# A two-layer mixture-of-experts block: index copy, first result tile, ScalarE table and last stores moved

**Trace summary.** The page is one execution under the profiler, slowest core; times in us unless marked ns, Lnnn a source line. Parts: engine busy times, 40 slices in busy tenths (PEclk is TensorE's granted clock), DMA queues, the critical chain, the costliest instruction groups (busy, mean ns, idle before and its releaser), DMA issues.

```text
span 1886.7 us, 26710 instructions
## 1 busy us (share of the span) xinstructions
PE 1644.7 (87%) x9796; PEld 960.7 (51%) x9797; DVE 681.7 (36%) x1679; ACT 308.3 (16%) x694; POOL 225.7 (12%) x358
## 2 busy tenths in 40 slices
PE   5999999989879999999795999999969979777772
PEld 3554446744546556665353444675546546444441
DVE  2094646652542122222122677563531111111112
ACT  4111126631200000000000401552200000000000
POOL 0000010000012122222121000000012111111111
PEclk9999999999879999999998999999979999999997
DMA  9349136011469999899998603100469999999994
GB/s 384 159 203 399 75 153 275 2 68 66 167 251 426 426 426 425 338 426 425 426 426 335 257 0 164 60 1 34 184 265 426 426 425 426 425 426 426 426 419 180
DMA packets 54392, 530.67 MB, mean 281 GB/s; under 512 B 11960, under 2 KB 12632, under 8 KB 24896
## 3 DMA queue, kind: packets, MB, share of 16 engines
q1 hardware_dynamic: 36608, 490.18, 62.0%
q0 software_dynamic: 15008, 29.24, 4.1%
q10 hardware_dynamic: 2720, 10.49, 1.5%
HBM read 520.87 MB, written 26.28 MB: 290 GB/s over the span
## 4 chain that ended last, share of the span: by engine, by line
PE 61%; DMA 28%; DVE 6%; ACT 2%; issue 1%; ACTq 0%; SPq 0%; POOL 0%; POOLq 0%; DVEq 0%
DMA ring<-in_e_down_dram 26%; PE ps L798 22%; PE ps L578 9%; PE ps L610 7%; PE ps L749 7%; PE ps L528 2%; PE ps L657 2%; PE ps L672 2%; PE ps L688 2%; PE ps L660 2%; DMA r<-y_dram 1%; PE ps L786 1%; PE ps L732 1%; PE ps L550 1%; PE ps L828 1%
## 5 line engine op out<-in xcount | busy, mean ns | idle before, releaser
L798 PE MATMUL ps<-ring,r 128*64 128x256 f32 (+1 forms) x3920 | 534.7, 427 | 80.2 <-DMA ring<-in_e_up_dram 33.8
L798 PEld LDWEIGHTS ps<-ring,r 128*64 128x64 f32 x3920 | 310.1, 138 | 289.9 <-issue 132.6
L798 PE MATMUL ps<-r 128*64 128x256 f32 (+1 forms) x1760 | 238.2, 423 | 31.6 <-DMA r<-in_e_up_dram 14.1
L1416 DVE TENSOR_TENSOR r<-r,ps 128x128 f32<-128x128 f32 x142 | 34.5, 284 | 540.5 <-PE ps L798 540.5
L798 PEld LDWEIGHTS ps<-r 128*64 128x64 f32 x1760 | 141.1, 137 | 120.8 <-issue 54.3
L578 PE MATMUL ps<-r,ring 128*128 128x512 f32 (+1 forms) x480 | 176.8, 527 | 3.7 <-ACT r L1551 2.1
L610 PE MATMUL ps<-ring,r 128*128 128x512 f32 (+1 forms) x384 | 159.2, 569 | 0.0
L749 PE MATMUL ps<-ring,r 128*128 128x512 f32 x320 | 140.9, 600 | 1.4 <-DVE r L1185 1.4
L578 PEld LDWEIGHTS ps<-r,ring 128*128 128x128 f32 x480 | 90.7, 191 | 91.3 <-issue 80.4
L1436 DVE TENSOR_TENSOR r<-ps,r 128x512 f32<-128x512 f32 x71 | 49.1, 692 | 215.4 <-PE ps L798 215.4
L1715 ACT ACTIVATE r<-ps 128x256 f32<-128x256 f32 x71 | 27.2, 383 | 559.4 <-PE ps L798 559.4
(11 more groups left out here) (193 smaller groups left out, 1422.9 us busy)
## 6 DMA issues: line engine op xcount, KB each, us to landing
ring<-in_e_gate_dram SPq DMA_DIRECT2D x44, 2048.0 KB, 33.0
ring<-in_e_up_dram SPq DMA_DIRECT2D x44, 2048.0 KB, 35.0
ring<-in_e_down_dram SPq DMA_DIRECT2D x44, 2048.0 KB, 35.4
ring<-in_w_mod_dram SPq DMA_DIRECT2D x24, 2048.0 KB, 17.7
r<-in_e_gate_dram SPq DMA_DIRECT2D x20, 2048.0 KB, 35.9
r<-in_e_up_dram SPq DMA_DIRECT2D x20, 2048.0 KB, 38.1
r<-in_e_down_dram SPq DMA_DIRECT2D x20, 2048.0 KB, 38.3
ring<-in_w_in_dram SPq DMA_DIRECT2D x8, 2048.0 KB, 20.2
```

The lines of the kernel that those rows point to most:

```text
L798: mm = pe.matmul(ps[g * B:(g + 1) * B, bank, 0:width], x, w[:, k, g * width:(g + 1) * width], start=(k == first), stop=(k == last), tile_p ...
```

**Timings so far.**

| | before |
|---|---|
| time, median of 3 (range) | 1885.49 us (1885.48 to 1887.08) |
| the profiled execution: time, span | 1888.61 us, 1886.7 us |
| TensorE busy | 1644.7 us (87% of the span) |
| VectorE busy | 681.7 us (36%) |
| ScalarE busy | 308.3 us (16%) |
| GpSimd busy | 225.7 us (12%) |
| moved by DMA | 530.67 MB, mean 281 GB/s |
| chain that ended last | PE 61%, DMA 28%, DVE 6%, ACT 2%, issue 1% |

**Reference program.**

```python
def hier_moe(h, ...):
    ...
    eid = (grp[:, None] * N_PER_GROUP + top_i).reshape(-1)      # two experts per token
    ...
    def expert_block(args):
        xb, e = args
        hdn = jax.nn.silu(xb @ e_gate[e]) * (xb @ e_up[e])
        return hdn @ e_down[e]
    ...
    y = ybuf[dest] * gate.reshape(-1)[order][:, None].astype(t.dtype)
    out = jnp.zeros_like(t).at[tok_sorted].add(y)

# each layer
x = x + g1 * (jnp.concatenate([ya, yb, o_g, o_w], axis=-1) @ w_out[l])
hx2 = rms_norm(x, norm2_g[l]) * (1 + sc2) + sh2
x = x + g2 * hier_moe(hx2, *moe_p)
```

**Change tried.**

- In the block loop GpSimd copies a block's scatter indices right after its gather has been issued, once the scatter before has landed, and waits for the result rows only ahead of the scatter itself. The first block is taken out of the loop.
- The result tile 0 is loaded in two transfers of 512 KB, with a semaphore for the second; VectorE waits for it between its two additions.
- After the loads of layer 0's results are issued, ScalarE runs a one-column square root on a constant.
- The four stores of the output are issued by SyncE and no longer by GpSimd.

```diff
@@ SyncE, behind all weights
+            for i in range(XT):
+                sp.wait_ge(x_done[DEPTH - 1], i + 1)
+                sp.dma_start(out[0, i * P:(i + 1) * P, :], xres[:, i, :]).then_inc(out_stored, 16)
+            sp.wait_ge(out_stored, 16 * XT)
@@ VectorE, combine
                 ve.wait_ge(y_added[layer], i + 1)
+                if i == 0:
+                    ve.wait_ge(second_in, 16 * (layer + 1))
@@ ScalarE, behind the expert blocks
-                for i in range(tiles_of(layer)):
-                    ac.dma_start(y_pair[i], y_dram[layer][0:rows, :].rearrange("(c i p h) n -> i p c (h n)", c=2, p=P, h=2)[i]
-                                 ).then_inc(tile_in[i], 16)
+                y = y_dram[layer][0:rows, :].rearrange("(c i p h) n -> i p c (h n)", c=2, p=P, h=2)
+                ac.dma_start(y_pair[0][:, 0, :], y[0][:, 0, :]).then_inc(tile_in[0], 16)
+                ac.dma_start(y_pair[0][:, 1, :], y[0][:, 1, :]).then_inc(second_in, 16)
+                for i in range(1, tiles_of(layer)):
+                    ac.dma_start(y_pair[i], y[i]).then_inc(tile_in[i], 16)
+                if layer < DEPTH - 1:
+                    nc.scalar.activation(qk_std[:, 6:7], eps, ACT.Sqrt, bias=eps, scale=1.0 / D).then_inc(root_table, 1)
@@ GpSimd, the block loop
-                with po.Fori(0, blocks) as q:
+                po.wait_ge(xgT_psum[layer], 2)
+                gather(2)
+                po.wait_ge(idx_copied[layer], 3)
+                gather_go()
+                scatter(0)
+                po.wait_ge(idx_copied[layer], 4)
+                po.wait_ge(y_ready[layer], 2)
+                scatter_go()
+                with po.Fori(1, blocks) as q:
...
                     gather_go()
-                    po.reg_add(count, q, 2)
+                    po.reg_add(count, 16 * q, 0)
                     po.wait_ge(consts_in, 48)
-                    po.wait_ge(y_ready[layer], count)
+                    po.wait_ge(scattered[layer], count)
                     scatter(q)
                     po.reg_add(count, 2 * q, 4)
                     po.wait_ge(consts_in, 48)
                     po.wait_ge(idx_copied[layer], count)
+                    po.reg_add(count, q, 2)
+                    po.wait_ge(consts_in, 48)
+                    po.wait_ge(y_ready[layer], count)
                     scatter_go()
@@ GpSimd, behind the loop
-                if layer == DEPTH - 1:
-                    for i in range(tiles):
-                        po.wait_ge(x_done[layer], i + 1)
-                        po.dma_start(out[0, i * P:(i + 1) * P, :], xres[:, i, :]).then_inc(out_stored, 16)
-            po.wait_ge(out_stored, 16 * XT)
```

More of the change, by code:

```diff
@@ L314, in hybrid_flow_block @@
         y_added, x_done, g2_ready = sems("y_added"), sems("x_done"), sems("g2_ready")
-        out_stored = sem("out_stored")
+        out_stored, second_in, root_table = sem("out_stored"), sem("second_in"), sem("root_table")
         xg_cleared = sem("xg_cleared")
```

**After the run.** Run time stayed within half a per cent, down by 0.29%.

| | before | changed |
|---|---|---|
| median (lowest to highest), 20 runs each | 1885.76 us (1882.05 to 1888.02) | 1880.67 us (1876.10 to 1883.81) |
| ratio to before, 95% interval | | 0.9971 (0.9964 to 0.9978) |
| span of the profiled execution | 1886.7 us | 1876.9 us |
| result rows of layer 0 ready | 1022.32 us | 1018.59 us |
| result rows of layer 1 ready | 1856.62 us | 1852.59 us |

The account below looks back on a forecast made before the run. The prediction took the expert blocks to follow the weights and the result loads to set the pace at the layer ends. Its terms, 0.9 + 0.8 - 0.3 = 1.4 us less, gave 1884.1 us, range 1882.2 to 1885.5.

Parts of the forecast that it names:

- the move of the last store: End of the kernel: issuing the last store from SyncE instead of GpSimd saves 0.8 us, partly through a shorter end.
- The early scatter indices: Last scatter of each layer: with indices already copied, the scatter starts 0.45 us earlier; 0.9 us less over two layers.
- The split first tile and the early table: Layer ends: VectorE begins tile 0 about 1.3 us earlier and the root's table load goes; both gain nothing.
- The earlier stores' toll on the last load: End of the kernel: earlier stores share DMA engines with the last tile's load, behind one more issue; 0.3 us lost.
- The rival: Block loop: GpSimd's wait for the previous scatter outlasts the result rows, 0.06 us in 71 blocks, 1888.5 us; slower by over 0.2%: 0.03.

**Why the prediction was wrong.**

The forecast was 1.4 us less, 1884.1 us in a range of 1882.2 to 1885.5; the kernel became 5.1 us faster, 1880.67 us, with a ratio of 0.9971 (0.9964 to 0.9978). The prediction had given a gain of over 0.2% a chance of 0.06.

**The main cause.** GpSimd no longer is the last engine to finish. Behind GpSimd's last work the program needs about 6.7 us more until it ends, with nothing recorded in them. Three kernels with GpSimd last show it, each from where GpSimd was free: 6.8 us after the landing it waited for in the kernel before, 6.6 us when it only waited for stores that SyncE had issued, 6.7 us when it issued the stores and did not wait. Where SyncE issued the stores and waited for them, 0.4 us followed the landing, in the changed kernel and with the stores alone moved. In the changed kernel GpSimd is free after the last scatter, near 1856 us, so its 6.7 us would run out around 1863 (worked out, as no record shows them), beside the loads and additions of the last tiles. Moving the stores and their wait alone gave 1880.70 us against 1886.20 us (ratio 0.9973), and all the rest of the change without it gave 1887.74 us (ratio 1.0008).

**The step that failed.** The prediction gave the move of the last store 0.8 us, "part of it for a shorter way to the end of the 9 us that follow the addition". The direction was right and the size was off: this term measured 7.0 us (the tail was 10.0 us, not 9, and became 3.0 us). Of these, 0.25 us is the shorter way from the last addition to the store's issue, 0.3 us the store's quicker landing, and 6.4 us the end behind the landing, 6.8 us before and 0.4 us now. The rows needed were in the trace of before: the last store's landing, 2.9 us after its issue at 1876.98, ends near 1879.9 in a span of 1886.7, and 6.8 us of silence ask whose they are. Beyond a part of its 0.8 us the prediction put them at nothing without a reason; it did not ask which engine they follow. The issue itself, on which it spent its argument, is worth little: the last store lands in 2.6 us from SyncE and in 2.9 us from GpSimd. The Trainium skill has a difference of that size for the start of a transfer (DMA: Bandwidth & Descriptors, Specifications: about 0.6 us to the first byte from the hardware generator, about 1 us from GpSimd's software one), and the landings here agree with it: tenths of a microsecond, not the 7.

**The early scatter indices**, forecast to give 0.45 us at the end of each layer, are a second step that failed: the scatter did begin 0.4 us earlier after the ready rows, at the end of both layers, but no gain from it shows. After layer 0, tile 1's additions began 12.7 us after the rows were ready, where it had been 12.8 us. Four other executions gave 12.5 us with the early copy, and 12.7, 12.6 and 13.1 us without it, so 0.1 us is nothing. The split ate it: it puts one more issue, 0.45 us, ahead of tile 1's load, which therefore went out 4.60 us after the ready rows in both kernels with copy and split, and 4.55 to 4.56 us in the four without. The prediction had counted that issue at the end of the kernel only. At the end of layer 1 the last load took longer by more than the 0.4 us, as told below. The whole change without the moved stores was no faster (ratio 1.0008), so the 0.9 us in the sum are not borne out.

**The split first tile and the early table**, nothing forecast: no gain came from either, and the split cost the issue just named. It brought tile 0 forward by some 1.2 us at the end and 1.5 us after layer 0 (forecast 1.3 us), worked out from the ready rows without the scatter's 0.4 us. The root finished 1.05 us before tile 1's additions even began (1030.27 and 1031.32), and VectorE takes it up behind them.

**The earlier stores' toll on the last load**, forecast 0.3 us, measured 1.6 us: the last tile's additions began 1.2 us later after the ready rows, in spite of the 0.4 us gained ahead. Each part does it by itself. Here are the six profiled executions, with the time from the ready rows to the last tile's additions and the output that was moved between the first load's issue and the last load's landing:

| kernel | rows to additions | output moved |
|---|---|---|
| before | 17.46 us | 0.49 MB |
| only the final wait moved to SyncE | 17.21 us | 0.45 MB |
| only the stores and the wait moved | 18.82 us | 1.02 MB |
| only the stores moved, GpSimd waits | 18.46 us | 0.80 MB |
| all but the moved stores and wait | 18.24 us | 0.84 MB |
| changed | 18.68 us | 1.06 MB |

The toll is DMA time: loads and stores together ran at a mean of 342 to 350 GB/s in all six, so every MB of output that went ahead came on top of the loads' 4.19 MB. The Trainium skill says that each DMA engine takes turns between the queues that have work, packet by packet (DMA: Bandwidth & Descriptors, Queues, rings and completion order); the longer wait for the load, 0.83 us before and 2.00 us after, agrees with that. More output goes ahead in the two kernels with the split tile, whose first store is issued 6.4 and 6.9 us after the first load, against 8.2 us before. With SyncE's stores and no split it was 8.1 and 7.9 us, hardly sooner, and why more went ahead there stays open.

**The rival**, GpSimd's new wait for the scatter before: it did not come true. (Its 0.06 us in 71 blocks are 4.3 us, which on 1884.1 give 1888.4 us and not 1888.5.) In the changed kernel's trace that wait held GpSimd up once, for 0.3 us, ahead of an index copy, and never a scatter: all 71 waits ahead of the scatters, 221.4 us in sum, ended with VectorE's result rows.

**The sum, mended** from the traces near the end: 7.0 us less in the tail, 1.2 us more up to the last tile, 0.1 us less at layer 0 is 5.9 us less, inside the interval of the ratio (4.1 to 6.8 us less). The same count of the tail and the way to the last tile gives, for the others, 5.5 us less for the stores alone (measured 5.1), 0.8 us more for all but the stores (measured 1.5, interval -0.4 to 3.4), 2.8 us less with only the wait moved (measured 2.6), and 0.3 us more for the stores on SyncE with GpSimd waiting (measured 1.1, interval -0.9 to 3.0).

**What to carry to other kernels.**

Read the end of a span as a stage of its own: set the last landing against the span's end, and if microseconds of silence lie between, ask which engine finished last and let another one do the final waiting. Once the final wait was elsewhere, GpSimd's 6.7 us no longer showed in the span, so the last issue and the last wait are two separate choices, and here the wait was worth 2.6 us by itself and both together 5.1 us. And output stores that run while the last result is still being loaded take DMA time from that load, here up to 1.6 us.

**What the runs showed of the hardware.**

- The end behind GpSimd costs 6.6 to 6.8 us in four profiled executions (before, all but the stores, SyncE storing with GpSimd waiting, GpSimd storing with SyncE waiting), against 0.4 us behind SyncE in two (the changed kernel, the stores alone). The 6.6 to 6.8 us came whichever of the two engines had issued the transfers. What GpSimd does in that time no record shows; it stays open.
- Loads and stores under way together shared the DMA engines at an unchanged total: 342 to 350 GB/s in all six profiled executions, from the first result load's issue at the end of layer 1 to the last one's landing, while the output's part in it went from 0.45 to 1.06 MB.
- The granted clock of TensorE differed between executions in the same stretch (0.91 and 1.00 of full speed from 400 to 420 us), and 112 matmuls took 50.05 or 48.35 us. That is a third of the 5.1 us under study, so single spans could not have settled this case. The 48.35 us stood in the changed kernel, with the stores alone and with only the wait moved, the 50.05 us in the other three. Whether that is more than chance, one execution of each cannot tell; the counts above fall inside the measured intervals without it.
